# A two-block transformer kernel in one launch: small transfers moved to the weights' queue, the context read in four pieces

### What is the reference?

```python
def reference(x, ..., ctx_2, ...):
    x = first_block(x, ...)              # h = rmsnorm(x); proj = h @ w_in; attention; @ w_out
                                         # u = causal_dwconv(rmsnorm(x) @ w_up); x += (silu(gate) * up) @ w_down
    return second_block(x, c_2, ctx_2, ...)

def second_block(x, c, ctx, c_ctx, ada_w, ...):
    for i in range(2):
        shift, scale, gate = split(silu(c) @ ada_w[i] + ada_b[i], 3)
        h_lat = rms_norm(x, pre_norm[i]) * (1 + scale) + shift
        h_ctx = rms_norm(ctx, pre_norm[i]) * (1 + scale_c) + shift_c      # ctx is first used here
        ...                                                               # pool_branch, mla_branch
        x = x + gate * rms_norm(y_lat, post_norm[i])
        if i == 0:
            ctx = ctx + gate_c * rms_norm(y_ctx, post_norm[i])
    return x
```

### Which lines change?

The transfers of four constants (`stick`, `onehot`, the bias table, `sinks`) and of the first four vectors, with the wait for the memset that goes before the vectors, are taken from ScalarE's queue. SyncE issues them behind the four slices of x and the first four weight chunks. ScalarE keeps two issues (the identity and the attention norm) and then comes to its first activation, which brings its table load. The context's single 2 MB load becomes four loads of 512 columns each (512 KB), one behind every four splits in the first of the two turns of the down-projection. The thresholds of the waits follow.

```diff
-        ACT_VECS, POOL_VECS = slice(0, 4), slice(4, None)
+        SP_VECS, POOL_VECS = slice(0, 4), slice(4, None)
@@ sync
             load_x(2)
             load_x(3)
+            for dst, src in ((stick, "stick"), (onehot, "onehot")):
+                sp.dma_start(dst[:], consts[src]).then_inc(consts_loaded, 16)
+            sp.dma_start(table[0:N_BUCKETS, :], t["rel_bias_table"]).then_inc(consts_loaded, 16)
+            sp.dma_start(sinks[:, :], bass.AP(t["a_sinks"].tensor, 0, [[0, P], [1, HEADS_A]])).then_inc(consts_loaded, 16)
+            sp.wait_ge(vecs_cleared, 1)
+            for (tile, row), n, src in VECS[SP_VECS]:
+                sp.dma_start(vec_rows[row:row + n, tile, :], src.rearrange("(r p) -> r p", p=P)).then_inc(vecs_loaded, 16)
             for j in range(RING, N_FIRST):
                 load_first(j)
@@ scalar
             act.dma_start(attn_rows[:, :], t["attn_norm"][0].rearrange("(r p) -> r p", p=P)).then_inc(attn_loaded, 16)
-            for dst, src in ((stick, "stick"), (onehot, "onehot")):
-                act.dma_start(dst[:], consts[src]).then_inc(consts_loaded, 16)
-            act.dma_start(table[0:N_BUCKETS, :], t["rel_bias_table"]).then_inc(consts_loaded, 16)
-            act.dma_start(sinks[:, :], bass.AP(t["a_sinks"].tensor, 0, [[0, P], [1, HEADS_A]])).then_inc(consts_loaded, 16)
-            act.wait_ge(vecs_cleared, 1)
-            for (tile, row), n, src in VECS[ACT_VECS]:
-                act.dma_start(vec_rows[row:row + n, tile, :], src.rearrange("(r p) -> r p", p=P)).then_inc(vecs_loaded, 16)
@@ scalar, down-projection
-            act.dma_start(xn4[:, TT:, :], t["ctx_2"][0].rearrange("(t p) d -> p t d", p=P)).then_inc(ctx_loaded, 16)
+            CTX_PIECES = 4
+
+            def load_ctx(q):
+                sl = slice(q * D // CTX_PIECES, (q + 1) * D // CTX_PIECES)
+                act.dma_start(xn4[:, TT:, sl], t["ctx_2"][0][:, sl].rearrange("(t p) d -> p t d", p=P)).then_inc(ctx_loaded, 16)
+
             step, mid = len(DOWN_ORDER), place(DOWN_ORDER, FT // CK_T) + RING
             for i in range(D // W // 2):
                 last = i == D // W // 2 - 1
                 if last:
                     his(act, C_DOWN, i, step, RING, RING + DOWN_AHEAD)
                     panel_squares(act, 2, i * 2 - 1, x_junk[:, :])
-                his(act, C_DOWN, i, step, RING + DOWN_AHEAD, mid + 3)
+                at = RING + DOWN_AHEAD
+                if not last:
+                    for q in range(CTX_PIECES):
+                        his(act, C_DOWN, i, step, at, at + RING)
+                        load_ctx(q)
+                        at += RING
+                his(act, C_DOWN, i, step, at, mid + 3)
...
-                            norm_squares(act, n_pool_ctx, lambda e, i: e.wait_ge(ctx_loaded, 16), 0, xn4[:, 0, :])
+                            norm_squares(act, n_pool_ctx, lambda e, i: e.wait_ge(ctx_loaded, 16 * CTX_PIECES), 0, xn4[:, 0, :])
...
-            dve.wait_ge(ctx_loaded, 32)
+            dve.wait_ge(ctx_loaded, 16 * 5)
@@ tensor
-                pe.wait_ge(vecs_loaded, 16 * len(VECS[ACT_VECS]))
+                pe.wait_ge(vecs_loaded, 16 * len(VECS[SP_VECS]))
```

### What does the profiler show before the change?

The page is one execution under the profiler, slowest core; times in us unless marked ns, Lnnn a source line. Parts: engine busy times, 40 slices in busy tenths (PEclk is TensorE's granted clock), DMA queues, the critical chain, the costliest instruction groups (busy, mean ns, idle before and its releaser), DMA issues.

```text
span 2295.9 us, 30903 instructions
## 1 busy us (share of the span) xinstructions
PE 2269.0 (99%) x11041; PEld 1885.9 (82%) x11041; DVE 1678.0 (73%) x2399; ACT 1028.4 (45%) x1474; POOL 81.5 (4%) x115
## 2 busy tenths in 40 slices
PE   8999999999999999999999999999999999999998
PEld 6878888888888888788888888888888799999986
DVE  5479976688788887666659676766785788788864
ACT  5575655565555555443452222222322544543433
POOL 1023200000000000000000000000000100000000
PEclk9999999999999999999999999999999999999999
DMA  8966645676777676676746555555565367633344
GB/s 244 218 179 209 189 146 165 189 239 210 220 220 232 215 229 219 227 242 214 233 146 203 171 174 160 174 171 167 208 200 158 105 189 222 186 107 112 112 147 147
DMA packets 226233, 430.33 MB, mean 187 GB/s; under 512 B 13879, under 2 KB 38703, under 8 KB 225232
## 3 DMA queue, kind: packets, MB, share of 16 engines
q1 hardware_dynamic: 222400, 418.96, 58.9%
q10 hardware_dynamic: 3152, 9.83, 1.3%
q0 software_dynamic: 576, 0.14, 0.0%
HBM read 426.16 MB, written 2.72 MB: 187 GB/s over the span
## 4 chain that ended last, share of the span: by engine, by line
PE 90%; DVE 3%; DMA 2%; issue 2%; ACT 2%; DVEq 0%; SPq 0%; POOL 0%; ACTq 0%; POOLq 0%
PE ps L644 53%; PE ps L679 13%; PE ps L656 10%; PE ps L2661 2%; PE ps L2636 2%; PE ps L2697 1%; DMA raw<-in_w_up 1%; DVE lo L582 1%; PE ps L2675 1%; PE ps L2526 1%; DVE ustage L1838 1%; PE ps L693 1%; PE ps L2423 1%; PE ps L2689 1%; ACT ustage L1399 1%
## 5 line engine op out<-in xcount | busy, mean ns | idle before, releaser
L578 ACT ACTIVATE hi<-raw 128x1024 fp32r<-128x1024 f32 x604 | 634.4, 1060 | 921.6 <-PE ps L644 424.9
L582 DVE TENSOR_TENSOR lo<-raw,hi 128x1024 fp32r<-128x1024 f32 x604 | 730.9, 1223 | 414.4 <-ACT hi L578 411.7
L613 DVE SCALAR_TENSOR_TENSOR ada_acc<-raw,csil,ada_acc 128x512 f32<-128x512 f32 x660 | 452.3, 750 | 6.6 <-DMA raw<-in_ada_w 6.6
L644 PE MATMUL ps<-hi,h_hi 128*128 128x512 f32 x960 | 382.1, 398 | 0.5 <-DVE lo L582 0.2
L644 PE MATMUL ps<-hi,h_lo 128*128 128x512 f32 x960 | 378.8, 395 | 0.0
L644 PE MATMUL ps<-lo,h_hi 128*128 128x512 f32 x960 | 378.7, 395 | 0.0
L644 PE MATMUL ps<-hi,g 128*128 128x512 f32 x704 | 224.9, 398 | 2.4 <-DVE lo L582 2.4
L644 PEld LDWEIGHTS ps<-hi,h_hi 128*128 128x128 f32 x960 | 180.8, 188 | 44.3 <-DVE lo L582 3.7
L644 PEld LDWEIGHTS ps<-hi,h_lo 128*128 128x128 f32 x960 | 180.8, 188 | 42.4
L644 PEld LDWEIGHTS ps<-lo,h_hi 128*128 128x128 f32 x960 | 180.9, 188 | 40.6
L644 PEld LDWEIGHTS ps<-hi,g 128*128 128x128 f32 x704 | 133.3, 189 | 33.5 <-DVE lo L582 2.9
(11 more groups left out here) (334 smaller groups left out, 3469.8 us busy)
## 6 DMA issues: line engine op xcount, KB each, us to landing
raw<-in_ada_w SPq DMA_DIRECT2D x176, 512.0 KB, 4.2
raw<-in_w_up SPq DMA_DIRECT2D x176, 512.0 KB, 4.5
raw<-in_w_down SPq DMA_DIRECT2D x88, 512.0 KB, 4.8
raw<-in_w_in SPq DMA_DIRECT2D x84, 512.0 KB, 4.6
raw<-in_pool_w_in SPq DMA_DIRECT2D x64, 512.0 KB, 4.5
raw<-in_mla_w_in SPq DMA_DIRECT2D x56, 448.0 KB, 3.9
raw<-in_w_out SPq DMA_DIRECT2D x32, 512.0 KB, 3.7
raw<-in_pool_w_out SPq DMA_DIRECT2D x32, 512.0 KB, 4.4
```

The source lines that it names most:

```text
L578: act.activation(hi[:, to, :, :], raw[:, slot, :, :], ACT.Copy).then_inc(hi_split, 1 + ada)
L582: dve.tensor_tensor(lo[:, to, :, :], raw[:, slot, :, :], hi[:, to, :, :].bitcast(F32), ALU.subtract).then_inc(lo_split, 1)
L613: ins = dve.scalar_tensor_tensor(acc, raw[:, slot, k, :], csil[:, v, kt:kt + 1], acc, ALU.mult, ALU.add)
L644: mm = pe.matmul(ps[:, bank, 0:n], tokens(a, kt0 + k, tok), w[:, slot, k, col0:col0 + n], start=first and k == 0 and s == 0, stop=last and ...
```

### What were the times without the change?

| what | value |
|---|---|
| time before, median of 3 runs | 2297.24 us (2295.66 to 2300.03) |
| the profiled execution: time / span | 2297.67 us / 2295.9 us |
| TensorE (PE) busy | 2269.0 us, 99% of the span |
| VectorE (DVE) / ScalarE (ACT) busy | 1678.0 us / 1028.4 us |
| bytes moved, mean rate | 430.33 MB, 187 GB/s |
| mean granted TensorE clock | 0.998 |
| PE's longest waits | 5.8 us and 3.1 us at the start, 2.4 us at line 644 |
| a chunk of `w_down`, issue to landing, median | 4.8 us |
| first chunk of `w_in`: issued at, landing after | 1.25 us, 5.9 us |
| third slice of x: issued at, landing after | 4.29 us, 12.5 us |
| the context load (2048 KB): issued at, landing after | 943.3 us, 11.6 us |

### What did the forecast say?

The prediction took TensorE to bound the kernel, busy for 2269.0 of 2295.9 us. Its terms, 4.0 us (context load) and 1.0 us (start), summed to 5.0 us, giving 2292.2 us, range 2289.8 to 2295.0.

### Faster or slower?

The kernel needs nearly the same time, 0.16% less.

| | before | after |
|---|---|---|
| median of 18 runs | 2297.80 us (2294.94 to 2301.32) | 2294.65 us (2292.22 to 2297.36) |
| ratio after / before | | 0.9984, 95% interval 0.9978 to 0.9991 |
| span of the profiled execution | 2295.9 us | 2292.7 us |
| TensorE busy | 2269.0 us | 2269.3 us |
| TensorE idle (span less busy) | 26.9 us | 23.4 us |

The kernel became faster by 0.16%: 3.7 us by the ratio (2.1 to 5.1 us by its interval), 3.15 us by the medians. The work of TensorE is unchanged, and its idle time fell by 3.5 us.

A forecast was written before the change was run, and what follows sets the result against it.

The forecast's parts named there:

- the sum of 5.0 us: Whole kernel: 4.0 us from the context load plus 1.0 us from the start, giving 2292.2 us.
- The context's term of 4.0 us: At the 2 MB context load (943.3 us): pieces remove 2.4 us of TensorE idle and 1.6 us of clock loss.
- The start's term of 1.0 us: At the launch: first matmul 0.7 to 0.8 us sooner, with slightly earlier first loads 1.0 us in all.
- the table load leaves the path: At the start: with ScalarE's table there at once, the first matmul (11.05) comes 0.7 to 0.8 us sooner.
- the third slice of x keeps pace: At the start: the slice waited for at 16.82 comes over 1 us sooner and doesn't take the gain back.
- A TensorE-bound rest hands it on to the end.: After both places: the rest is bound by TensorE and passes the 5.0 us on to the end, 2292.2 us.
- The way to a slower kernel: Context pieces: each stalls TensorE 0.6 us and loses 1.6 us of clock, 8.8 us against 5.0, 2301.0 us; slower 0.04.

The follow-up runs named there:

- the second profile: The kernel before, unchanged, profiled a second time and timed against itself: 2299.29 us against 2297.78, ratio 1.0003 (0.9994 to 1.0012).

### Why the time fell inside the forecast, and what the sum of 5.0 us had too large

**The outcome and its main cause.** The change made the kernel 0.16% faster (ratio 0.9984, 0.9978 to 0.9991; 2297.80 to 2294.65 us by medians). The main cause is the context's load. Issued as one 2 MB transfer just before the down-projection, it lies beside the refill of the weight ring; a weight load issued there took 10.5 us, the matmuls ran out of split weights, and in the profiled execution TensorE waited 2.4 us with its clock low afterwards (0.9 to 2.4 us over four executions, twice with the low clock). In four pieces, each behind four splits, there is no wait and no low clock between 940 and 980 us. With this part alone the kernel had the same ratio as with the whole change, 0.9984 (0.9975 to 0.9993). With the start's part alone it measured 0.9995 (0.9986 to 1.0004). The two intervals overlap, so that the context is the larger part rests on the traces as well: 3.1 us against 1.1 us on average, as worked out below.

**Why that place was sensitive.** Ahead of the down-projection the kernel's own chain ran through VectorE and ScalarE (staging of the up-projection's output, then a split at 943 us), so the weight load of 944.5 us could only then be issued; in the profile the transfers had fallen to 0 GB/s just before. The chain of waits of the kernel before has it (start, length, what), and below it stand the GB/s of 930 to 960 us in 40 equal slices, with 0 from 939.75 to 942.75 us:

```profile
937.48 1.67 DVE ustage L1838 x4
...
942.09 1.14 DVE ustage L1856
943.22 1.15 DVE lo L582
944.37 0.02 issue
944.38 0.04 SPq L564
```

```profile
GB/s 191 295 175 52 259 314 90 63 246 273 115 25 8 0 0 0 0 41 120 377 369 350 328 437 393 309 385 382 303 314 401 396 401 401 391 117 52 46 93 336
```

The same 2 MB issued in one piece behind the first four splits of the down-projection delayed a load nearly as long (9.91 us), but cost TensorE 0.4 us in the one execution that was profiled. So what cost time was the meeting of 2 MB with a drained ring, not the size of the transfer by itself. Four pieces issued together at the old place still showed a wait of 0.9 us. Only the waits in the traces show this; the timed ratios of these variants (0.9989 for the one piece later, 0.9990 for the four pieces at the old place, 0.9984 for the whole change) can't be told apart. "Issuing engines are not separate DMA queues" in the page "DMA: Bandwidth & Descriptors" of the Trainium skill says that transfers issued from different engines run on the same 16 DMA engines and interleave; the trace agrees, with a load on SyncE's queue at 10.5 us beside ScalarE's 2 MB, against a median of 4.8 us for loads of this kind.

**The context's term of 4.0 us: right mechanism, size taken from one execution.** The forecast for removing this wait read 2.4 us of waiting and 1.6 us of clock from a single trace and took them as what each execution loses. Of four profiled executions with the whole load at its old place, two lost 4.2 us (2.4 waiting, 1.8 clock), one 2.2 and one 0.9 us, the last two with no low clock: 2.9 us on average. From the end of the up-projection to the end of the kernel those four took 1361.0 us on average, and the two with the pieces in their places 1357.9 us: 3.1 us less. By these averages the term was 0.9 us too large. That is not resolved for certain: with the listed losses taken off, the same stretch still takes 1357.3 to 1359.1 us in the four, and the timed gain of this part alone, 3.7 us (1.6 to 5.7), allows either size.

What set the length of the wait is in the traces: it followed the weight load beside the context. That load took 10.5 us in the two executions that waited 2.4 us, 10.3 us where the wait was 2.2, and 9.0 us where it was 0.9; with four pieces at the old place it was 9.0 us and 0.9 us again. Why the load took 9.0 us in one execution and 10.5 in another is open. The two with the shorter waits were those with the new start, but if the new start always brought a loss smaller by 2.6 us (4.2 less the mean of 2.2 and 0.9), the start alone should have been 1.1 + 2.6 = 3.7 us faster, and it measured 1.1 us (0.9 slower to 3.2 faster). The one with 0.9 us was moreover the fastest of its eleven runs.

**The start's term of 1.0 us: right on average, too large for the profiled execution of the changed kernel.** The forecast was that the table load leaves the path (0.7 to 0.8 us), that slightly earlier loads add to it, and that the third slice of x keeps pace. The first matmul came at 10.22 instead of 11.05 us and the slice landed at 14.2 instead of 16.8. At the first vector transposes the three traces with the old start stand at 27.01 to 27.09 us, and the four with the new one (leaving out a fifth, in which extra products kept TensorE busy) at 25.50 to 26.66, on average 25.90: 1.1 us gained. But it was 0.35 us in the profiled execution of the changed kernel and 1.5 us in another. What varies is when TensorE comes up to full speed: the matmuls of the first chunk are 0.43 us apart and then 0.23, and the step came between 2.9 and 5.3 us or more behind the first matmul. With the old start the vector transposes moved little: in two of the three executions TensorE waited for the third slice of x (0.34 and 0.49 us), and in one of them the step came already near 14.4 us while they still stood at 27.09. That earlier work of the engine brings the step forward was tried: with products that nobody reads in the idle time ahead, the same chunk, started at the same 10.22 us as in the changed kernel, ran at 0.23 us apart from its second matmul on and ended at 13.1 instead of 15.5 us. The granted clock reads 1.00 in these first microseconds and doesn't show a lower level; the spacing of the matmuls is what points to one. "Part 1: The HAM clock gate" in the page "TensorE: Matmul & The Clock Gate" of the Trainium skill says that the array's clock starts at 1.2 GHz, that activity brings it to 2.4 GHz, and that the number of slow matmuls differs between runs of one kernel; the traces agree, with 0.43 and 0.23 us for 512 columns and six to twelve slow matmuls in seven executions without the added products.

**"A TensorE-bound rest hands it on to the end."** On average it does, but not in each pair of traces. In the profiled pair the changed kernel was 0.35 us ahead at the vector transposes and 0.86 us behind at the end of the up-projection (935.30 against 934.44). Between these marks it lost 1.8 us to a spell of low clock at 220 to 260 us, with TensorE busy, that the other lacked. From there to the end it won 4.1 us. 0.35 - 1.2 + 4.1 = 3.2 us, the difference of the spans. Whoever explains the total by this pair alone would credit the start with nearly nothing and the context with 4 us.

**The way to a slower kernel.** The fear that each piece opens a stall of its own (0.6 us of waiting and 1.6 us of clock, four times) was not borne out: TensorE had no wait between 930 and 1100 us in either kernel with the pieces behind the splits. A piece took 6.4 to 7.4 us to land in the changed kernel and 6.2 to 8.7 us with the context's part alone, and the weights beside it stayed ahead of the matmuls.

**The range and the chances.** The forecast was 2292.2 us, in a range of 2289.8 to 2295.0. The measured 2294.65 us lies inside by 0.35 us only, while two equal kernels differed by 1.5 us in their medians: that it fell inside owes something to luck. A gain of more than 0.2% (4.6 us) was given a chance of 0.56 and a smaller change one of 0.40, and the middle of the measurement is 0.16%. The sum of 5.0 us lay only 0.4 us above that bound, and the two parts by trace averages, 3.1 + 1.1 = 4.2 us, lie below it. The interval of the ratio, 2.1 to 5.1 us, holds both.

### What carries over to other kernels?

Look in the trace for large side transfers that are issued where a ring of loads has drained; here the wait was between 0.9 and 2.4 us in such a place, 0.4 us with the same transfer issued four chunks later, and none with pieces spread behind the chunks. Before a stall is put into a sum at full size, see in a second profile whether it has that size each time, above all where a part of it is a low clock. At the start of a launch, what counts is when work reaches TensorE, and also whether it has worked before that.

### What was not expected of the hardware?

- The step of TensorE's matmuls from 0.43 to 0.23 us apart moved, between executions with the same instructions at the start, from about 13.2 us to 15.5 us or later. An earlier start by 0.8 us was worth 0.35 us in one execution and 1.5 us in another.
- A low clock came in a stretch in which TensorE was busy all the time: 0.70 and 0.87 in the windows of 4 us from 236 to 244 us in the profile of after, 1.00 in both in that of before. What set it off stays open.
- A wait of 2.4 us was followed by a low clock (0.62 for 4 us before, 0.66 in the second profile), and one of 2.2 us in another execution was not.
- Two equal kernels differed by 1.5 us in their medians (11 and 21 runs), at a ratio of 1.0003 (0.9994 to 1.0012). A difference of that size between two medians shows nothing by itself here.
